# A routed expert layer on one core: blank slots left out of the gathers and of y's stores, which GpSimd scatters by a table

## The edit

Blank slots get a number beyond the last row (4096, as `row_no` is lowered by 4096 and the sums begin at 4096), and the gathers from the fourth expert on, given a bounds check, leave them out; the first three gathers, whose buffers hold nothing yet, take a list clamped to the last row. y is stored by GpSimd with an indirect DMA whose table `y_row` has slot numbers, and for blank slots a number out of bounds. So a blank row of y is never written, and all 53 blocks of y are zeroed in the projection in place of the 21 spare ones. The last expert's store remains direct, in two parts, on ScalarE. GpSimd issues the store of expert e-6 behind the gather of expert e; the store of expert 29 stands ahead of the gathers of the lower rows, that of expert 30 behind them. Last, SyncE issues two of the first weight loads once the last rows of u are stored, and no longer waits for the first gather before them. In the diff, `...` stands for lines left out.

```diff
...
 CAP = 96
+BLANK = 4096
+Y_BLANK = 65536
 PAST = (SEQ - 1) // CAP
...
     ("thresholds", PAST), ("block_no", EXTRA), ("slot_base", NE), ("block_at", EXTRA + 1),
-    ("before", P), ("ones", P), ("slot_no", P), ("row_no", NTX), ("group_prio", N_GROUPS), ("expert_prio", NE),
+    ("before", P), ("ones", P), ("slot_no", P), ("row_no", NTX), ("y_row", NE), ("group_prio", N_GROUPS), ("expert_prio", NE),
 ]
...
     c["slot_no"] = np.arange(P)[None, :] + np.zeros((P, 1))
-    c["row_no"] = np.arange(NTX)[None, :] * P + p
+    c["row_no"] = np.arange(NTX)[None, :] * P + p - BLANK
+    c["y_row"] = np.arange(NE)[None, :] * CAP + p
     c["block_at"] = (NE + np.arange(EXTRA + 1))[None, :] * CAP + np.zeros((P, 1))
...
                         sp.wait_ge(sem("zeroed"), 1)
-                    if ZEROS_FROM <= n < ZEROS_FROM + EXTRA:
-                        block_at = (NE + n - ZEROS_FROM) * CAP
+                    zeros = range((n - ZEROS_FROM) * NBLK // EXTRA, (n + 1 - ZEROS_FROM) * NBLK // EXTRA) if ZEROS_FROM <= n < ZEROS_FROM + EXTRA else ()
+                    for zero_block in zeros:
+                        block_at = zero_block * CAP
                         sp.dma_start(y_dram[block_at:block_at + CAP, :].rearrange("p (a c) -> p a c", c=2 * P),
...
                 sp.wait_ge(sem("tm_kd_stored"), 32)
-                sp.wait_ge(sem("zero_stored"), 16 * EXTRA)
+                sp.wait_ge(sem("zero_stored"), 16 * NBLK)
...
         slot_sum = sb("slot_sum", NE)
+        first_rows = tile(s, "first_rows", [P, 3], I32)
...
                 sp.wait_ge(sem("u2_stored"), 16 * NTX)
-                sp.wait_ge(sem("x_rows_loaded0"), 16)
                 sp.dma_start(first_down_raw[:], d["moe_w_down"][0]).then_inc(sem("w_down_loaded0"), 16)
                 sp.dma_start(second_raw[1][:], d["moe_w_up"][1]).then_inc(sem("w_up_loaded1"), 16)
+                sp.wait_ge(sem("x_rows_loaded0"), 16)
                 sp.dma_start(gate_raw2[:], d["moe_w_gate"][2]).then_inc(sem("w_gate_loaded2"), 16)
...
                 for b in range(3):
-                    pool.indirect_dma_start(x_rows[b][0:CAP, :], None, u2_dram, bass.IndirectOffsetOnAxis(ap=slot_row[0:CAP, b:b + 1], axis=0)
+                    pool.indirect_dma_start(x_rows[b][0:CAP, :], None, u2_dram, bass.IndirectOffsetOnAxis(ap=first_rows[0:CAP, b:b + 1], axis=0)
                                             ).then_inc(sem(f"x_rows_loaded{b}"), 16)
...
                     step(dve.tensor_tensor(add_parts[:], ident[:, 0:NR], ident[:, C:C + NR], ALU.add))
-                    step(dve.memset(slot_sum[:], 0.0))
+                    step(dve.memset(slot_sum[:], float(BLANK)))
...
                 dve.wait_ge(sem("rows_done"), NTX)
-                dve.tensor_tensor(slot_row[:, 0:NE], slot_sum[:], ps[:, ROWS_BANK, 128:128 + NE], ALU.add).then_inc(sem("slot_row_ready"), 1)
+                dve.tensor_tensor(slot_sum[:], slot_sum[:], ps[:, ROWS_BANK, 128:128 + NE], ALU.add).then_inc(sem("slot_sum_whole"), 1)
+                dve.wait_ge(sem("slot_sum_whole"), 1)
+                dve.tensor_scalar(first_rows[:], slot_sum[:, 0:3], float(SEQ - 1), None, ALU.min, ALU.bypass).then_inc(sem("slot_row_ready"), 1)
+                dve.tensor_copy(slot_row[:, 0:NE], slot_sum[:]).then_inc(sem("slot_row_ready"), 1)
                 dve.tensor_copy(count[:], ps[:, COUNT_BANK, 192:192 + NE]).then_inc(sem("slot_row_ready"), 1)
-                dve.wait_ge(sem("slot_row_ready"), 2)
+                dve.wait_ge(sem("slot_row_ready"), 3)
                 dve.wait_ge(sem("x_rows_loaded0"), 16)
...
         more_row = tile(s, "more_row", [P, 1], I32)
+        y_row, y_index = tile(s, "y_row", [P, NE], I32), sb("y_index", NE)
         gain = sb("norm_final_rows", D)
...
                     pool.wait_ge(sem("x_turned"), 3 * (e - 2))
-                    pool.indirect_dma_start(x_rows[e % BUFS][0:CAP, :], None, u2_dram, bass.IndirectOffsetOnAxis(ap=slot_row[0:CAP, e:e + 1], axis=0)
+                    pool.indirect_dma_start(x_rows[e % BUFS][0:CAP, :], None, u2_dram, bass.IndirectOffsetOnAxis(ap=slot_row[0:CAP, e:e + 1], axis=0), bounds_check=SEQ - 1, oob_is_err=False
                                             ).then_inc(sem(f"x_rows_loaded{e % BUFS}"), 16)
...
                 pool.memset(eps[:], 1e-6).then_inc(sem("eps_ready"), 1)
-                for e in range(BUFS, NE):
+                def store_y(e):
+                    pool.wait_ge(sem("y1_out"), e + 1)
+                    pool.wait_ge(sem("y2_out"), e + 1)
+                    pool.indirect_dma_start(y_dram, bass.IndirectOffsetOnAxis(ap=y_row[0:CAP, e:e + 1], axis=0), y_out[e % BUFS][0:CAP, :], None,
+                                            bounds_check=NE * CAP - 1, oob_is_err=False).then_inc(sem(f"y_stored{e % BUFS}"), 16)
+
+                for e in range(BUFS, 2 * BUFS):
                     bring_x(e)
+                pool.wait_ge(sem("y_row_ready"), 1)
+                for e in range(2 * BUFS, NE):
+                    bring_x(e)
+                    store_y(e - 2 * BUFS)
+                for e in range(NE - 2 * BUFS, NE - 3):
+                    store_y(e)
...
                     pool.wait_ge(sem("more_row_ready"), n)
-                    pool.indirect_dma_start(x_rows[0][0:CAP, :], None, u2_dram, bass.IndirectOffsetOnAxis(ap=more_row[0:CAP, 0:1], axis=0)
+                    pool.indirect_dma_start(x_rows[0][0:CAP, :], None, u2_dram, bass.IndirectOffsetOnAxis(ap=more_row[0:CAP, 0:1], axis=0), bounds_check=SEQ - 1, oob_is_err=False
                                             ).then_inc(sem("more_x_loaded"), 16)
...
                     pool.wait_ge(sem("more_over"), 1)
-                    pool.wait_ge(sem(f"y_stored{LAST_B}"), stored_to(LAST_B, NE) + 16)
+                    pool.wait_ge(sem(f"y_stored{LAST_B}"), stored_to(LAST_B, NE - 1))
+                    pool.wait_ge(sem("last_y_stored"), 32)
                     for t in range(NTR):
...
                 pool.wait_ge(sem("up2_done"), NE - 1)
+                store_y(NE - 3)
                 for b in range(BUFS):
...
                     bring_lower(t, early[:, t:t + 1], y_dram[0:EARLY * CAP, :], f"lower_loaded{t}")
+                store_y(NE - 2)
+                pool.wait_ge(sem("y_stored0"), stored_to(0, NE))
+                pool.wait_ge(sem("y_stored2"), stored_to(2, NE))
                 over_extra(pool, more, early_over, lower_again)
-                pool.wait_ge(sem(f"y_stored{LAST_B}"), stored_to(LAST_B, NE) + 16)
+                pool.wait_ge(sem(f"y_stored{LAST_B}"), stored_to(LAST_B, NE - 1))
+                pool.wait_ge(sem("last_y_stored"), 32)
                 pool.wait_ge(sem("more_over"), 1)
...
                     ins.then_inc(sem("y1_out"), 1)
-
-                def store(e, b):
-                    act.wait_ge(sem("y1_out"), e + 1)
-                    act.wait_ge(sem("y2_out"), e + 1)
-                    act.dma_start(y_dram[bass.ds(e * CAP, CAP), :], y_out[b][0:CAP, :]).then_inc(sem(f"y_stored{b}"), 16)
...
                     tanh2(e)
-                    if not is_at(e, 0):
-                        store(e - 1, pb)
                     if is_at(e, 1):
...
                 act.wait_ge(sem("y1_out"), NE)
-                act.dma_start(y_dram[(NE - 1) * CAP:(NE - 1) * CAP + C, :], y_out[LAST_B][0:C, :]).then_inc(sem(f"y_stored{LAST_B}"), 16)
+                act.dma_start(y_dram[(NE - 1) * CAP:(NE - 1) * CAP + C, :], y_out[LAST_B][0:C, :]).then_inc(sem("last_y_stored"), 16)
                 act.wait_ge(sem("down2_done"), NE)
...
                 act.wait_ge(sem("y2_out"), NE)
-                act.dma_start(y_dram[(NE - 1) * CAP + C:NE * CAP, :], y_out[LAST_B][C:CAP, :]).then_inc(sem(f"y_stored{LAST_B}"), 16)
+                act.dma_start(y_dram[(NE - 1) * CAP + C:NE * CAP, :], y_out[LAST_B][C:CAP, :]).then_inc(sem("last_y_stored"), 16)
                 act.wait_ge(sem("y_stored0"), stored_to(0, NE))
...
                     dve.wait_ge(sem("extra_rows_done"), 1)
-                    dve.tensor_copy(slot_row[:, NE:NBLK], ps[:, 3, 0:EXTRA]).then_inc(sem("extra_rows_ready"), 1)
+                    dve.tensor_scalar(slot_row[:, NE:NBLK], ps[:, 3, 0:EXTRA], float(BLANK), None, ALU.add, ALU.bypass).then_inc(sem("extra_rows_ready"), 1)
                     dve.wait_ge(sem("extra_rows_ready"), 1)
...
                     if e == 0:
+                        dve.tensor_scalar(y_index[:], slot_row[:, 0:NE], float(BLANK), float(Y_BLANK), ALU.is_ge, ALU.mult).then_inc(sem("y_index_ready"), 1)
+                        dve.wait_ge(sem("y_index_ready"), 1)
+                        dve.tensor_tensor(y_row[:], y_index[:], cst("y_row"), ALU.add).then_inc(sem("y_row_ready"), 1)
                         weights_begun()
...
```

## The program it belongs to

```python
h = concat([meta, x]);  u = rmsnorm(h, norm_mix);  z = u @ w_in
h = h + concat([rwkv7_mix(z_a, ...), retention_mix(z_b, gn_w)]) @ w_out
u = rmsnorm(h, norm_ffn)

def hier_moe(u, ...):                       # 1024 tokens, 4 groups of 8 experts
    g_p, g_idx = top_k(softmax(u @ w_rg + b_rg), 1)          # one group
    e_p, e_idx = top_k(softmax(logits of that group), 2)     # two of its experts
    weight = g_p * e_p / sum(e_p)
    # for each of the token's two experts e:
    hid = silu(x @ w_gate[e]) * (x @ w_up[e])                # 1024 -> 512
    y = hid @ w_down[e]                                      # 512 -> 1024
    out[token] += y * weight
out = rmsnorm(h + hier_moe(u), norm_final)[meta tokens dropped]
```

## Baseline

| | |
|---|---|
| time, median of 3 runs | 1325.01 us (1323.16 to 1327.0) |
| the profiled execution | 1323.95 us, span 1322.1 us, granted clock 0.976 |
| TensorE (PE) busy | 1233.6 us, 93% |
| VectorE (DVE) busy | 880.9 us, 67% |
| ScalarE (ACT) busy | 335.6 us, 25% |
| GpSimd (POOL) busy | 119.6 us, 9% |
| HBM read, written | 295.48 MB, 69.37 MB |
| chain that ended last, largest part | load of third_down_raw, 23% of the span |

### One profiled run, no edit

How to read it: one execution, slowest core, us unless ns; L and a number is a source line. 1 busy time by engine, 2 the same in 40 slices (tenths; PEclk the granted TensorE clock), 3 DMA queues, 4 the chain that set the end, 5 groups by cost and what they waited for, 6 DMA issues and landing times. The chain is left out here.

```text
span 1322.1 us, 33966 instructions
## 1 busy us (share of the span) xinstructions
PE 1233.6 (93%) x14836; PEld 963.2 (73%) x14836; DVE 880.9 (67%) x1851; ACT 335.6 (25%) x725; POOL 119.6 (9%) x111
## 2 busy tenths in 40 slices
PE   7999999999999989999997899989999998899995
PEld 6999999999999778888875466655555555555652
DVE  6456566589989156777775577766666666566646
ACT  6535424212342154333421011101111111011114
POOL 2011011000000032111121000000000000000022
PEclk9999999999999989999998899999999999999997
DMA  6136656773644596755647999999999999999997
GB/s 242 49 126 167 179 172 152 219 217 112 180 126 130 174 324 196 238 177 177 203 129 232 358 395 407 406 400 407 407 411 409 403 403 403 403 403 420 431 416 283
DMA packets 153839, 366.45 MB, mean 277 GB/s; under 512 B 53472, under 2 KB 109024, under 8 KB 141552
## 3 DMA queue, kind: packets, MB, share of 16 engines
q1 hardware_dynamic: 143808, 329.75, 69.3%
q0 software_dynamic: 5888, 20.97, 4.5%
q10 hardware_dynamic: 4032, 14.16, 2.7%
HBM read 295.48 MB, written 69.37 MB: 276 GB/s over the span
## 5 line engine op out<-in xcount | busy, mean ns | idle before, releaser
L1249 PE MATMUL ps<-u_hi,w_hi 128*128 128x344 f32 (+1 forms) x712 | 234.0, 329 | 0.1
L1249 PE MATMUL ps<-u_lo,w_hi 128*128 128x344 f32 (+1 forms) x712 | 230.1, 323 | 0.0
L1249 PE MATMUL ps<-u_hi,w_lo 128*128 128x344 f32 (+1 forms) x712 | 229.3, 322 | 0.0
L2741 DVE STREAM_TRANSPOSE x_t<-x_rows 32x256 f32<-32x256 f32 x384 | 167.1, 435 | 13.2 <-DMA x_rows<-u_rows,slot_row 6.3
L1249 PEld LDWEIGHTS ps<-u_hi,w_hi 128*128 128x128 f32 x712 | 135.1, 190 | 5.1 <-issue 3.3
L1249 PEld LDWEIGHTS ps<-u_hi,w_lo 128*128 128x128 f32 x712 | 135.0, 190 | 0.0
L1249 PEld LDWEIGHTS ps<-u_lo,w_hi 128*128 128x128 f32 x712 | 135.0, 190 | 0.0
L2965 ACT ACTIVATE y_out<-ps 64x512 f32<-64x512 f32 x64 | 37.9, 592 | 249.0 <-PE ps L3316 248.6
L3057 DVE STREAM_TRANSPOSE h_t<-hid 32x128 f32<-32x128 f32 x256 | 77.5, 303 | 6.2
L2956 ACT ACTIVATE act<-ps 128x256 f32<-128x256 f32 x32 | 12.3, 384 | 237.1 <-PE ps L3282 211.1
L3040 DVE SCALAR_TENSOR_TENSOR hid<-hid,ps 128x256 f32<-128x256 f32 x32 | 13.5, 421 | 83.2 <-PE ps L3282 83.2
(11 more groups left out here) (445 smaller groups left out, 2340.7 us busy)
## 6 DMA issues: line engine op xcount, KB each, us to landing
first_down_raw<-in_moe_w_down SPq DMA_DIRECT2D x11, 2048.0 KB, 42.4
second_up_raw<-in_moe_w_up SPq DMA_DIRECT2D x11, 2048.0 KB, 37.6
second_down_raw<-in_moe_w_down SPq DMA_DIRECT2D x11, 2048.0 KB, 42.7
third_gate_raw<-in_moe_w_gate SPq DMA_DIRECT2D x10, 2048.0 KB, 34.5
third_up_raw<-in_moe_w_up SPq DMA_DIRECT2D x10, 2048.0 KB, 37.6
third_down_raw<-in_moe_w_down SPq DMA_DIRECT2D x10, 2048.0 KB, 43.4
gate_raw<-in_moe_w_gate SPq DMA_DIRECT2D x10, 2048.0 KB, 35.0
up_raw<-in_moe_w_up SPq DMA_DIRECT2D x10, 2048.0 KB, 38.1
```

What stands on the lines that cost most here:

```text
L1249: mm = pe.matmul(z_of(n, r_), w[n % 3][:, k_, :], a[:, k_, c0:c1], start=(k_ == 0 and i == 0), stop=(k_ == KD - 1 and i == 2))
L2741: ins = dve.transpose(turned[g * 32:(g + 1) * 32, :, j * 32:(j + 1) * 32], rows[j * 32:(j + 1) * 32, :].rearrange("t (k q f) -> t k q f", ...
```

## Forecast, written ahead of the run

Weight loads on full DMA engines were taken to set the pace until about 1210 us, then TensorE. Sum: -17 - 2.5 + 1 + 2 + 1 = -15.5 us, giving 1309.5 us, between 1300 and 1325 us.

## On the chip

New time over old: 1.0101, so slower.

The changed kernel takes 1340.29 us (median of 3 runs, 1335.28 to 1342.09) against 1325.01 us; the ratio is 1.0101, with a 95% interval of 1.0069 to 1.0132. It is slower by 15 us, where 15.5 us less were forecast. The profiled execution took 1342.09 us, its span is 1340.2 us.

The account below looks back on a forecast made before the run.

Parts of the forecast that it names:

- The weight loads set the pace until about 1210 us: Expert stage: DMA engines full at 405 GB/s from 850 to 950 us; TensorE the limit only from 1210 us on.
- 6.9 MB less to move up to the last wait for weights: Expert stage: about 26 gathers and 27 stores of 384 KB each lose about a third, 0.131 MB on average.
- 17 us back for them: Expert stage: 6.9 MB taken off the DMA queues, at 405 GB/s, come back as 17 us less.
- strongest other side: Expert stage: blanks relieve few engines, full ones set the pace; with scatters, store order about 1332 us; slower overall 0.12.
- Nothing in the sum for GpSimd's scatters in the expert stage: Expert stage: GpSimd's scatter replaces ScalarE's issue, no time added; only the other side had some 5 us with store order.
- 2 us for the order of the last stores: Tail: store of block 29 ahead of the eight lower gathers, that of block 30 behind them, adds 2 us.
- 1 us for zeroing 32 more blocks: Projection, where TensorE is the limit: 32 more zero blocks, 12.6 MB, add 1 us.
- 2.5 us back for two earlier loads: Before the first gather lands, 720.5 to 727.5 us: two loads issued in the queue's stop save about 2.5 us.
- 1 us for a slower first gather: Around 720.5 to 727.5 us: the two loads issued there slow the first gather by about 1 us.

## Looking back

### Why the prediction was wrong

The main cause: the forecast gain did not come, since the rows left out are on few of the 16 DMA engines, and the weight loads, which set the pace, wait for the fullest one. What was added, the move of y's stores to GpSimd's queue and the place of the last ones behind eight gathers, then made the kernel 15 us slower. The prediction divided the bytes taken away, 6.9 MB, by the rate of all engines together, 405 GB/s, and so expected 17 us back. That holds only if each engine is relieved by the same amount. In the changed kernel the first parts of a `down` load land 15 us after its issue and the last after 45.8 us, where before it was 36 and 44 us. With the slots of each block dealt to the partitions in another order, so that blank slots lie evenly over the engines, and the last expert's two direct stores cut into twelve for it, the same kernel took 1313.0 us in place of 1340.3, and three experts 51.7 us in place of 53.7. The 27 us between the two are what the placing of the blanks is worth; 23 of them are in the expert stage. With nothing left out on the same queue it took 1337.3 us: left out unevenly the rows brought nothing, evenly 24 us, more than the 17 forecast. That each engine holds a run of exactly six of a block's 96 partitions is inferred: the trace does not name the engines.

The pace can be worked out for the fullest engine, as an estimate. For three experts (nine loads of 2 MB, six gathers and stores) it has 72 packets of weights of 16 KB and, with all its rows, 36 packets of 4 KB: before, 72 x 643 ns + 36 x 177 ns (the mean of its two kinds) = 52.7 us (measured 52.9); in the changed kernel 72 x 658 ns + 36 x 179 ns = 53.8 us (measured 53.7). With the blanks dealt evenly it has 24 of the small packets: 72 x 646 ns + 24 x 179 ns = 50.8 us (measured 51.7 from start to start of experts, 51.2 from end to end of their `down` products). Some engines still hold up to one row more than others in each block, and the parts of a load still land over 10.4 us.

The Trainium skill, "DMA: Bandwidth & Descriptors", section "Why a DMA increments its semaphore by 16 and not by 1", says that a DMA runs on up to 16 engines that finish independently, that each adds one to the semaphore, and that a tile of 96 partitions goes over all 16. By that rule a load waits for its last engine; the 16 landings of each load, from 15.0 to 45.8 us in the changed kernel, agree.

Point by point:

- The weight loads set the pace until about 1210 us: right. TensorE was busy 93.33 of 100 us before, and is 98.23 with the blanks dealt evenly.
- 6.9 MB less to move up to the last wait for weights: right, it is 7.84 MB over the whole span, with one 4-byte packet of 10 ns left for each of 1918 rows left out.
- 17 us back for them, the bytes divided by the rate of all engines: this step failed. The pace went from 52.9 to 53.7 us for three experts. The prediction had named this very mechanism as its strongest other side, at 1332 us, and gave it too small a chance.
- Nothing in the sum for GpSimd's scatters in the expert stage: not so. With all rows gathered and stored but the stores on GpSimd's queue, the kernel took 1337.3 us by scatters and 1338.0 us by direct stores, and the weight packets 656 ns in both in place of 643: 72 x 13 ns is 0.9 us for three experts. The expert stage was 569.7 us in the trace of the first and 562.5 in that of the second (559.2 before), so 3 to 10 us. So the move to the queue costs, not the table. Whether it is the queue itself or the later places in GpSimd's program at which the stores stand is left open.
- 2 us for the order of the last stores: too small. The store of expert 30 stood behind eight gathers of 512 KB in GpSimd's queue and took 15.6 us to land, and the gathers of upper rows began 15.2 us after the last product in place of 8.2. With the last two of GpSimd's stores given back to ScalarE the kernel took 1327.6 us, and it was 8.4 us again. So 7 us of delay in place of 2 (5 to 7 us in the four traces that have this order).
- 1 us for zeroing 32 more blocks, 2.5 us back for two earlier loads, 1 us for a slower first gather: with the zeroing and the early loads alone the kernel took 1324.2 us, a ratio of 0.9989 (0.9964 to 1.0014). The zeroing is hidden, and the loads brought nothing that can be told: in the changed kernel's trace they went out at 732.5 us, since the four issues before them ended only at 728.8 us, and in the kernel with these two parts alone they went out 4.1 us earlier than before and gained nothing. The changed kernel's expert stage began 4.2 us later in its trace than before (730.4 for 726.2 us), but with the same first part it began at 724.3 to 730.9 us in other traces.

Taken together: 3 to 10 us for the move of the stores to GpSimd's queue in the expert stage, 7 us for the last stores, and of the forecast 17 us next to nothing, as 1337.3 us with nothing left out and 1340.3 us with the blanks left out show. One thing does not fit into this: with blank rows left out of the gathers alone, and the stores direct on ScalarE's queue as before, the kernel took 1318.5 us, 6.6 us less than before, though its rows were left out as unevenly (the parts of a load landed over 22.1 us). Its weight packets took 636 ns in place of 643, which by the working above gives 52.0 us for three experts in place of 52.7, some 7 us over the whole stage (an estimate). So an uneven relief can bring something through quicker packets; why it did here, and not with the stores on GpSimd's queue (658 ns), wasn't found.

### What to carry to other kernels

Bytes taken off a full DMA are worth their whole time only where they come off the engine that is fullest; before dividing by the whole rate, ask which partitions the bytes belong to, and look at how far apart the 16 parts of a load land. If only some partitions of a transfer have work, deal them out so that each share of the partitions has as many: here that was a change of two tables, with the last store cut to fit, and was worth 27 us. Count what a move to another queue costs by itself, and keep a store that others wait for out of the queue in which long gathers stand.

### What the runs showed of the hardware

- The longest links of the chain of waits, 40 to 46 us from issue to landing of a `down` load, look alike in the kernel before and in the changed one (43.60 and 45.84 us); a load's last landing alone does not tell that four engines had their part after 15 us.
- A DMA share of 1.01 over a window does not say that every engine was needed: from 850 to 950 us the changed kernel had 1.01 at 397 GB/s, and the one with evenly dealt blanks 1.01 at 405 GB/s and TensorE 6.7 us busier.
- Stores of the same rows made the weight packets 13 ns longer (656 for 643 ns) when GpSimd issued them between its gathers than when ScalarE did. The Trainium skill, "DMA: Bandwidth & Descriptors", section "Latency and other measured facts", has as its best guess for two slower engines that the rings of GpSimd's queue lie behind memory ports which those engines use. No run here can show that.
- After some of its waits for loads TensorE is slower for a while. In the changed kernel it was idle for 2.38 us until 1074.83 us, the sixteen products behind that took 5.35 us, and the granted clock from 1074 to 1080 us is 0.72, so for part of it the lower level of 1.2 GHz; in the kernel before it was idle for 1.39 us until 1047.30 us, and sixteen such products took 3.65 us. The `down` products of the second buffer, in the changed kernel and in the one with evenly dealt blanks (count, busy us, mean ns, idle before):

```profile
L3339 PE MATMUL ps<-second_down_raw,h_t 128*64 128x512 f32 x176 | 46.6, 679 | 14.9 <-DMA second_down_raw<-in_moe_w_down 14.9
```

```profile
L3347 PE MATMUL ps<-second_down_raw,h_t 128*64 128x512 f32 x176 | 39.9, 596 | 6.3 <-DMA second_down_raw<-in_moe_w_down 6.3
```

  The granted clock from 850 to 950 us is 0.95 in the first and 1.00 in the second. The second buffer shows it most: in the changed kernel the mean is 652 ns for the first and 595 for the third. What these products cost apart from the waits was not tested, so a part of the 27 us may have come by way of the clock.
